# Weight sums of the seven-product pairs formed by GpSimd in place of VectorE

## What was changed

The four subtracts of each pair move from VectorE's program to GpSimd's, where they run in one row for each pair, in the same order and with the same semaphores. VectorE now waits for the sums before it forms their rests. The load of a ring slot that last held a seven-product unit waits, besides `lo_ready`, for all four sums of that pair. GpSimd's own late loads (`mid_again`, `gain_again`) are issued between the sums of the third pass.

```diff
@@ sp: down @@
                 u = Pos(U0[f"down{h}"] + DOWN_UNITS * part + j)
+                if j >= RING and DOWN[j - RING][0]:
+                    sp.wait_ge(sem("t_sums"), 4 * SEVEN_OF[u.count() - RING - j % 2] + 4)
                 if seven_products:
@@ gpsimd @@
+        def weight_sums(n):
+
+            number, rows = SEVEN_OF[n], plain_rows(raw)
+            pool.wait_ge(sem("raw_loaded2"), Pos(n).loads())
+            wait(pool, sem("t_used"), 2 * number - 1)
+            pool.tensor_tensor(t_sum[:, 1, :], rows[:, 1, :], rows[:, 0, :], ALU.subtract).then_inc(sem("t_sums"), 1)
+            pool.wait_ge(sem("raw_loaded3"), Pos(n + 1).loads())
+            pool.tensor_tensor(t_sum[:, 0, :], rows[:, 3, :], rows[:, 1, :], ALU.subtract).then_inc(sem("t_sums"), 1)
+            pool.wait_ge(sem("t_sums"), 4 * number + 1)
+            wait(pool, sem("t_used"), 2 * number)
+            pool.tensor_tensor(t_sum[:, 2, :], rows[:, 3, :], t_sum[:, 1, :], ALU.subtract).then_inc(sem("t_sums"), 1)
+            pool.wait_ge(sem("t_sums"), 4 * number + 3)
+            pool.tensor_tensor(t_sum[:, 3, :], rows[:, 2, :], t_sum[:, 2, :], ALU.subtract).then_inc(sem("t_sums"), 1)
+
         pool.wait_ge(sem("mid_stored"), 16)
...
+        for n in sorted(SEVEN_OF):
+            weight_sums(n)
+            if 2 * SEVEN <= SEVEN_OF[n] < 3 * SEVEN:
+                load_again(SEVEN_OF[n] - 2 * SEVEN)
+                if SEVEN_OF[n] == 3 * SEVEN - 1:
+                    for k in range(SEVEN, 8):
+                        load_again(k)
@@ vector @@
         def t_rest(number, pair):
 
+            dve.wait_ge(sem("t_sums"), 4 * number + 3 + pair)
             dve.wait_ge(sem("t_hi_ready"), 2 * number + pair + 1)
@@ vector: prepare @@
-            first_sum(n - 1)
-            second_sum(n - 1)
             plain_rest(n - 1, slice(0, 1))
-            last_sums(n - 1)
             plain_rest(n, slice(2, 4))
             for pair in range(2):
                 t_rest(number, pair)
@@ vector: up @@
             if i == 3:
 
-                first_seven = U0[f"down{h}"] + 2
-                first_sum(first_seven)
-                second_sum(first_seven)
-                last_sums(first_seven)
                 for pair in range(2):
                     t_rest(12 * h, pair)
```

More of the change, by code:

```diff
@@ L659, in _, with load_again @@
             pool.dma_start(mid[:, t, :], x[0, t * P:(t + 1) * P, :]).then_inc(sem("x_again"), 16)
-        pool.wait_ge(sem("mid_stored"), 16)
[L662 to L669, removed]
+        def load_again(n):
+            t, b = divmod(n, 4)
+            pool.wait_ge(sem("unit_used"), U0["down1"] + 4 * n)
+            cols = slice(W * b, W * b + W)
+            pool.dma_start(mid_again[:, t, cols], mid_dram[:, D * t + W * b:D * t + W * b + W]).then_inc(sem("mid_back"), 16)
+            if t == 0:
+                gain = bass.AP(norm_mlp_post.tensor, W * b, [[0, P], [1, W]])
+                pool.dma_start(gain_again[:, cols], gain).then_inc(sem("gain_loaded"), 16)
@@ L2408, in up_lo @@
                                   ALU.subtract).then_inc(sem("s_lo_ready"), 1)
[L2410 to L2434, removed]
         def plain_rest(n, rows):
```

## The program it belongs to

```python
    h = rms_norm(x, norm_mlp_pre[l])
    u = jnp.square(jax.nn.relu(h @ w_up[l]))
    x = x + rms_norm(u @ w_down[l], norm_mlp_post[l])
```

## The kernel as it stood

| what | value |
|---|---|
| time, median of 2 runs | 1692.05 us |
| span of the profiled execution | 1689.5 us |
| TensorE matmuls busy | 1679.0 us, 99% |
| VectorE busy | 1095.9 us, 65% |
| ScalarE busy | 881.9 us, 52% |
| GpSimd busy | 61.0 us, 4% |
| the four sums on VectorE, 24 of each | 682 to 695 ns one |
| granted TensorE clock | 0.9 or more of full speed in all slices |

### One profiled run, no edit

How to read it: one execution, slowest core, us unless ns; L and a number is a source line. 1 busy time by engine, 2 the same in 40 slices (tenths; PEclk the granted TensorE clock), 3 DMA queues, 4 the chain that set the end, 5 groups by cost and what they waited for, 6 DMA issues and landing times.

```text
span 1689.5 us, 23861 instructions
## 1 busy us (share of the span) xinstructions
PE 1679.0 (99%) x8444; PEld 1396.5 (83%) x8444; DVE 1095.9 (65%) x1556; ACT 881.9 (52%) x1318; POOL 61.0 (4%) x114
## 2 busy tenths in 40 slices
PE   9999999999999999999999999999999999999997
PEld 7888888888888888788888878888888888888886
DVE  6444456766655554465666576757978567569798
ACT  6444446866665665444444464445555444455553
POOL 1000011100110101000000000000000000000000
PEclk9999999999999999999999999999999999999999
DMA  8666665766666769667767557665666666658664
GB/s 265 196 187 186 194 193 145 197 174 168 175 177 174 211 179 309 216 198 252 271 225 233 188 166 249 191 192 180 214 197 207 199 183 183 189 181 267 209 213 145
DMA packets 163539, 341.13 MB, mean 202 GB/s; under 512 B 11648, under 2 KB 14672, under 8 KB 162928
## 3 DMA queue, kind: packets, MB, share of 16 engines
q1 hardware_dynamic: 156944, 319.27, 60.7%
q0 software_dynamic: 6368, 20.54, 5.3%
q10 hardware_dynamic: 128, 0.03, 0.0%
HBM read 329.21 MB, written 10.58 MB: 201 GB/s over the span
## 4 chain that ended last, share of the span: by engine, by line
PE 98%; DVE 1%; issue 0%; ACT 0%; DVEq 0%; ACTq 0%
PE ps L1159 13%; PE ps L871 11%; PE ps L873 11%; PE ps L872 11%; PE ps L1161 7%; PE ps L686 6%; PE ps L688 6%; PE ps L687 6%; PE ps L1195 4%; PE ps L1197 4%; PE ps L1196 4%; PE ps L1210 2%; PE ps L1212 2%; PE ps L1211 2%; PE ps L936 1%; PE ps L958 1%
## 5 line engine op out<-in xcount | busy, mean ns | idle before, releaser
L1775 DVE TENSOR_TENSOR w_lo<-raw,w_hi 128x1024 fp32r<-128x1024 f32 x524 | 636.2, 1223 | 467.0 <-ACT w_hi L1284 455.8
L1284 ACT ACTIVATE w_hi<-raw 128x1024 fp32r<-128x1024 f32 x547 | 575.1, 1057 | 500.9 <-PE ps L688 147.7
L1159 PE MATMUL ps<-h_all,w_hi 128*128 128x512 f32 x960 | 336.5, 396 | 0.0
L871 PE MATMUL ps<-w_hi,h_all 128*128 128x512 f32 (+1 forms) x800 | 314.5, 393 | 0.0
L873 PE MATMUL ps<-w_hi,h_all 128*128 128x512 f32 (+1 forms) x800 | 309.0, 386 | 0.0
L872 PE MATMUL ps<-w_lo,h_all 128*128 128x512 f32 (+1 forms) x800 | 308.7, 386 | 0.0
L1161 PE MATMUL ps<-h_all,w_lo 128*128 128x256 f32 x960 | 268.0, 279 | 0.0
L1159 PEld LDWEIGHTS ps<-h_all,w_hi 128*128 128x128 f32 x960 | 180.2, 188 | 43.5
L1161 PEld LDWEIGHTS ps<-h_all,w_lo 128*128 128x128 f32 x960 | 180.9, 188 | 0.1
L871 PEld LDWEIGHTS ps<-w_hi,h_all 128*128 128x128 f32 x800 | 150.2, 188 | 36.2 <-issue 7.5
L873 PEld LDWEIGHTS ps<-w_hi,h_all 128*128 128x128 f32 x800 | 150.2, 188 | 30.5
(11 more groups left out here) (358 smaller groups left out, 1958.4 us busy)
## 6 DMA issues: line engine op xcount, KB each, us to landing
raw<-in_w_in_dram SPq DMA_DIRECT2D x239, 512.0 KB, 4.0
raw<-in_w_down_dram SPq DMA_DIRECT2D x128, 512.0 KB, 4.5
raw<-in_w_up_dram SPq DMA_DIRECT2D x124, 512.0 KB, 4.0
raw<-in_w_out_dram SPq DMA_DIRECT2D x32, 512.0 KB, 4.3
bias<-bias_table POOLq DMA_DIRECT2D x72, 128.0 KB, 4.0
raw<-in_w_branch_b_dram SPq DMA_DIRECT2D x16, 512.0 KB, 5.7
raw<-in_w_branch_c_dram SPq DMA_DIRECT2D x16, 512.0 KB, 5.1
gate_dram<-stage SPq DMA_DIRECT2D x12, 512.0 KB, 6.3
```

The lines of the kernel that those rows point to most:

```text
L871: pe.matmul(acc, h_hi[:, kc, tok], w_hi[:, slot, k, 0:cols], start=kc == 0, stop=False)
L1159: pe.matmul(ps[:, bank + b, :], w_hi[:, j % RING, k, cols], h_all[:, kc, :, :].rearrange("p a n -> p (a n)"), start=kc == 0, stop=False)
L1284: act.activation(w_hi[:, slot, :, :], raw[:, slot, :, :], ACT.Copy).then_inc(sem("hi_ready"), 1)
L1775: dve.tensor_tensor(w_lo[:, slot, :, :], raw[:, slot, :, :], w_hi[:, slot, :, :].bitcast(F32), ALU.subtract).then_inc(sem("lo_ready"), 1)
```

## Expected

TensorE was taken to bound the kernel, at 98% of the chain and 10.2 us a round. Delay of 20 x 1.5 = 30 us, less 10 us of slack, gave plus 20 us: 1711 us, range 1692 to 1738.

## Timing with the edit

Slower: a run takes 2.5% more time than it did.

The changed kernel takes 1733.93 us (1731.66 to 1736.20, two runs) against 1692.05 us: 41.9 us more, a ratio of 1.0248 with a 95% interval of 1.0232 to 1.0264. The profiled execution has a span of 1730.3 us.

The account below looks back on a forecast made before the run.

Parts of the forecast that it names:

- The step that failed: Ring reload with sums, 9.4 us, and VectorE-GpSimd exclusion, 11.4 us, taken separately against TensorE's 10.2 us; 1.2 to 1.8 us over.
- a loop of reload and sums: Ring slot 2's reload waits for all four sums: landing 4.5, next slot 1.3, three sums 3.6; 9.4 us, near 10.2.
- The price of a GpSimd subtract: Sums on GpSimd: each subtract takes twice VectorE's 0.60 us spacing, four take 4.8 us; no row prices it.
- The landing: Reload of the pair's ring slots: landing takes 4.5 us, the next slot some 1.3 us more, then three sums 3.6 us.
- The exclusion: VectorE's own subtracts, 6.6 us a round, may exclude GpSimd's 4.8 us while they read: 11.4 us, 1.2 over the period.
- The count and the slack: Five later rounds in each of four passes, 20 x 1.5 = 30 us, less about 2.5 us slack per pass, 10 us.
- VectorE's relief buys nothing: VectorE's weight preparation: with 2.5 us of slack before TensorE, the 2.5 us of VectorE time freed per round gain nothing.
- The way to the other side: Rival: VectorE and GpSimd overlap and the slack absorbs the rest, no loss, 1691 us; chance 0.2.

## Looking back

### Why the prediction was wrong

The direction was right, slower, and the time of 1733.93 us lies near the top of the range of 1692 to 1738 us. But I forecast 1711 us, a loss of 20 us, and 41.9 us were measured, more than twice that. The mechanisms were named; how they add up, and what slack gives back, was wrong.

**The main cause.** GpSimd's subtracts and VectorE's exclude each other, and that waiting lies in a loop with the reload of the ring. Four GpSimd sums take 8.1 us a round, of which about 5.1 us are their own (1.28 us each) and 3.0 us are waits for VectorE. Only after the fourth are the pair's two ring slots reloaded, and 4.1 us go from that issue to the next first sum. The loop closes in 12.2 us, and TensorE's own work for a round is 10.2 us. The 12.2 us take both: with VectorE's rests cut to one column and the late reload kept, the kernel took 1692.62 us, and with the late reload alone added to the kernel before, 1693.94 us.

**The step that failed.** I had both mechanisms and both prices, and worked them out side by side: a loop of reload and sums of 9.4 us, under the period, and an exclusion of 6.6 + 4.8 = 11.4 us as a limit of its own. From these I took 1.5 us a round over the period, and 10 us of slack against 20 such rounds. The waits that exclusion makes belong in the loop. With the durations of the changed kernel it is 4.1 + 5.1 + 3.0 = 12.2 us, 2.0 us over. This step gave away some 13 us of the 22 that were missing, the slack the rest.

**The price of a GpSimd subtract** I took as twice VectorE's 0.60 us spacing, 1.2 us, without a row for it. Measured alone it is 1.28 us, started 1.25 us apart. A good guess, and not what was missing.

**The landing** I took as 4.5 us with 1.3 us more for the second slot, and three sums behind it. Measured, the first sum follows a landing of 4.0 us, and outside pass 3 the second rarely waited for the other slot, as exclusion held it up longer. My loop was too short because its sums were, not its landing.

**The exclusion** was right as a limit, though no row before showed it, and I gave it 11.4 us where it is 10.87. It shows once the reload is out of the way: with slot 2, which only the first two sums read, reloaded after these two, the kernel took 1712.32 us with rounds of 10.87 us, and memory of their own for the sums left VectorE's rounds there. That kernel took 1708.41 us all the same, as the sums started further ahead of TensorE. VectorE then has no idle time: 6.28 us of its own and 4.6 us of waits. So the late reload, on top of the exclusion, makes up over half of the loss: without it the loss was 19.1 us in place of 41.9. Most of the rest goes with VectorE's load: with the rests of the eight-product units cut to one column too, most rounds took 10.2 us and the kernel 1698.99 us, 5.9 us over.

**The count and the slack.** I took 20 rounds at 1.5 us, less 10 us of slack: in each of four passes the 2.5 us by which VectorE's last rest came before TensorE wanted it. The loop has 15 rounds at about 2.0 us over in passes 1, 2 and 4. Those of pass 3, where GpSimd also issues loads and the second sum waits for the other slot's landing (1.29 us at 1558.72), are 12.8 us long (first sums at 1543.87 and 1595.20, four rounds), 2.6 over; that this landing is the reason was not tested. 15 x 2.0 + 5 x 2.6 = 43 us. On TensorE, from a fixed matmul of a pass's first pair to the same one of the next pass, passes 1 to 3 grew by 8.9, 9.8 and 12.0 us, and pass 4, up to the end, by 9.8: 40.5 us of the 40.8 by which the span grew. So of the 10 us of slack that I subtracted only some 2 came back. The second round of a pass did lose less than 2.0 us (0.4 to 1.5), but other rounds lost more. A loop that runs over its period shows its excess in every round, and uses up a slack only once.

**That VectorE's relief buys nothing** was right. With two sums on each engine the kernel took 1693.28 us, a ratio of 0.9999 to the kernel before: no loss, and no gain though VectorE had less to do.

**The way to the other side**, that the engines overlap and slack absorbs the rest, had a chance of 0.2. The trace shows them in turns: of 24 third sums the median took 2.27 us, where one alone takes 1.3. The Trainium skill, "SBUF — State Buffer", section "Who interferes with whom", says that a VectorE instruction with two SBUF inputs contends with a GpSimd instruction that reads SBUF, and not with one that only writes it. The runs agree, with their numbers: GpSimd subtracts grew from 1.28 to 2.33 us, copies from 0.61 to 1.70 us, and memsets stayed at 0.52 to 0.53 us.

### What to carry to other kernels

Before work is moved to an idle engine, list what both engines read at the same time: if their operations exclude each other, add the waits to the duration of the moved work, and put that duration into every loop that it lies in, above all buffer reload, work, reload. Then compare each loop with the period of the busiest engine: a loop under it cost nothing here, one over it cost its excess in every round (2.0 us in 10.2, 41.9 us in all). And release each buffer after its last reader, not after the last of the group: waiting for two sums instead of four took the loss from 41.9 to 19.1 us.

### What the runs showed of the hardware

- VectorE's subtracts with two SBUF inputs and GpSimd's reads take turns, by nearly whole instructions: the one that waited ended 1.07 to 1.16 us after the other where its own length is 1.22 or 1.28. A GpSimd subtract of 128x512 float32 took 1.28 us alone and up to 2.33 us behind a VectorE subtract of 128x1024. That is 1.05 us more; VectorE's 1.22 us grew to 2.16 us. For VectorE a GpSimd sum cost 1.15 us of waiting, nearly its whole length.
- One GpSimd input is enough: a copy of 128x512 took 0.61 us alone and up to 1.70 us. A memset of the same size kept 0.53 us beside VectorE's subtracts, and they kept their 1.23 us.
- When exclusion fills VectorE's time, its order decides. Moving one subtract of 0.68 us ahead of another took 1719.46 us to 1694.94 us, as a wait of 1.20 us a round for ScalarE went.
- A wait of a few microseconds can cost TensorE more than its length. After 2.55 us without work (in the kernel with the early reload and the short eight-product rests) the granted clock fell from 1.00 to 0.63 and 0.68 for some 3 us, with matmuls 0.43 us apart in place of 0.227. In the changed kernel the clock fell once, to 0.75 over the stretch from 1594 to 1600 us, after a wait of 1.91 us. Eight matmuls were 0.43 us apart, and the ten from 1593.12 took 1.7 us longer than at 0.227 us. A wait of 1.90 us, one round earlier, left it at 1.00.
- GpSimd takes about twice VectorE's time for this subtract (1.28 us against 0.68 us). The Trainium skill, "GPSIMD Engine Reference", section "3.1 Elementwise — side-by-side cycle accounting", gives a ratio of 1.96 for an addition of 2048 elements; the ratio here, for a subtract of 512 elements, is 1.88, close to it.
